# A stage between two loops dissolved: keys fetched earlier, own tokens' receptance and gate moved into the last tile of a states loop

### What is the reference?

```python
def mix(i):                       # token shift both ways
    return h + d_prev * mu[0, i] + d_next * mu[1, i]
r = mix(0) @ w_rkv[0];  k = mix(1) @ w_rkv[1];  v = mix(2) @ w_rkv[2]
xw, xa, xg = mix(3), mix(4), mix(5)
decay, a_gate = ...               # from tanh(xw @ w1) @ w2 and (xa @ a1) @ a2
g = sigmoid(xg @ g1) @ g2
y = wkv7_scan(r, decay, k_dir, v, -kk, b_dir)   # both directions, a 64x64 state per head
out = (groupnorm(y) + bonus) * g @ w_o
```

### What was edited?

`windows` is removed. Its parts go to three places. The 14 key gathers are issued by GpSimd in `mix_project`, after the scatter of the second value round, into the memory of the first layer's activations, once every mixed input has been formed. `states` takes the rest: gathers, own-token inputs on VectorE and weight loads while tile 6 is merged and tile 7 prepared; the hidden product of the gate and seven of eight receptance tiles in the last tile's merges; the eighth, the gate products and their copies among the last links. Buffers are shared so that all fits: receptance weights lie over the keys, gathered rows over work buffers of the tiles. Some copies go from ScalarE to VectorE, and the wide mixing instructions become one per 128 features. The diff, cut to its core:

```diff
@@ mix_project, queue of SyncE @@
+                sp.dma_start(fetch[:, :], io["gather"]).then_inc(s_fetch, 16)
...
-                sp.wait_ge(s_pick, BLOCKS + 1)
-                sp.dma_start(scr["own_rstd"], own_rstd[:, :]).then_inc(s_hid, 16)
+                    if r == len(rounds) - 3:
+                        sp.wait_ge(s_hid, 32)
+                        sp.wait_ge(s_pick, BLOCKS + 1)
+                        sp.dma_start(scr["own_rstd"], own_rstd[:, :]).then_inc(s_hid, 16)
@@ mix_project, GpSimd @@
+                def fetch_keys():
+
+                    pool.wait_ge(s_fetch, 16)
+                    pool.wait_ge(s_hid, 32)
+                    for i in range(RS):
+                        pool.wait_ge(s_st[i], 16 * (KEYS // RS))
+                    pool.wait_ge(s_y, 2 * len(steps))
+                    pool.wait_ge(s_pick, BLOCKS + 1)
+                    for n in range(NPOS):
+                        at = bass.IndirectOffsetOnAxis(fetch[:, G_POS + n:G_POS + n + 1], 0)
+                        pool.indirect_dma_start(kall[:, n, :, :].rearrange("p k t -> p (k t)"), None, scr["key"],
+                                                at).then_inc(s_key, 16)
+
                 pool.wait_ge(s_place, 16)
-                for r, (job, _hf, _part) in enumerate(rounds):
+                for r, (job, _hf, part) in enumerate(rounds):
                     if job == "v":
                         scatter(r)
+                        if r == len(rounds) - 4:
+                            fetch_keys()
                 old_sems.clear(pool)
+                pool.wait_ge(s_key, 16 * NPOS)
@@ the stage between the two is gone @@
-def windows(nc, sems, old_sems, io, scr, rows, kall, first, k_o, hn_o, wide_h, v_o, hid_o, r_o, g_o):
...
-def states(nc, sems, io, scr, kall):
+def states(nc, sems, old_sems, put_sems, io, scr, fetch, keys, first, k_o, hn_o, wide_h, v_o, hid_o, r_o, g_o):
...
@@ states, buffers @@
+        low = b.sb("low", [P, 2 * D])
+        w2, a2 = low[:, 0:D], low[:, D:2 * D]
+        once = b.sb("once", [P, EDGE * (KT * CH + LINE) + KT * RG + D])
+        bounds = np.cumsum([0, LEN, LEN, LEN, LEN, LEN, LEN, NPOS * (CH + 1)])
+        kk, sq, inv, sg, ag, reset, ep = (once[:, int(bounds[n]):int(bounds[n + 1])] for n in range(7))
...
+        vg, ve = low[:, 0:D], low[0:2, D:2 * D]
+        w0 = keys[:, 0:KT * D].rearrange("p (k n) -> p k n", k=KT)
+        g2a = keys[:, KT * D:KT * D + D]
...
+        r_bank = (pa[:, 0, :], pa[:, 1, :], pw[:, :])
+        g_bank = tuple(pg[:, n, :, :].rearrange("p c t -> p (c t)") for n in range(2)) + (pw[:, :],)
@@ states, queue of SyncE @@
+                def load_own():
+
+                    sp.wait_ge(s["dve"], V_N * KT)
+                    sp.dma_start(g1, io["g1"].rearrange("(k p) n -> p k n", p=P)).then_inc(s["g"], 16)
+                    sp.dma_start(g2a, io["g2"][0:P, :]).then_inc(s["g"], 16)
+                    sp.dma_start(g2b, io["g2"][P:RG, :]).then_inc(s["g"], 16)
+                    for q in range(QUARTERS):
+                        r = slice(q * D // QUARTERS, (q + 1) * D // QUARTERS)
+                        sp.dma_start(w0[:, q * KQ:(q + 1) * KQ, :],
+                                     io["w_rkv"][0, r, :].rearrange("(k p) n -> p k n", p=P)).then_inc(s["w0"], 16)
...
+                        sp.dma_start(own_rstd[:, :], scr["own_rstd"]).then_inc(s["wc"], 16)
+                        sp.dma_start(gain[:, :], io["mix_gain"]).then_inc(s["wc"], 16)
+                        for n, m in enumerate((0, 5)):
+                            sp.dma_start(mu[:, n, :, :], io["mu"][m]).then_inc(s["wc"], 16)
+                        sp.wait_ge(s["zero"], 1)
+                        sp.dma_start(scr["snap"][SNAPS], first[:, 0:KT, :]).then_inc(s["first"], 16)
+                        sp.wait_ge(s["first"], 16)
                     if mid:
                         send_blocks(i + 1)
+                        if i + 1 == KT - 1:
+                            load_own()
                         return_blocks(i + 1)
@@ states, GpSimd @@
+                    if i + 1 == KT - 1:
+
+                        pool.wait_ge(s["dve"], V_N * KT)
+                        for m in range(EDGE):
+                            gather(hg[:, m, :], "h", G_OWN + m, s_h)
...
                     if late:
                         values(i)
+                    if i + 1 == KT - 1:
+                        for m in range(EDGE):
+                            gather(kg[:, m, :], "key", G_OWN + m, s_own_key)
+                        gather(vg, "vrow", G_VALUE, s_value)
+                        gather(ve, "vrow", G_VALUE + 1, s_value)
...
+                old_sems.clear(pool)
@@ states, ScalarE @@
+                def own_values():
+
+                    act.wait_ge(s["turn"], 1)
+                    act.copy(v_o[:, :, 0:OWN].rearrange("p (a k) t -> p a k t", a=2),
+                             pa[:, :, :].rearrange("p a (k t) -> p a k t", t=P)).then_inc(s["v"], 1)
+                    act.copy(v_o[:, :, OWN:WIN], pw[:, 0:2 * KT].rearrange("p (k t) -> p k t", t=2)).then_inc(s["v"], 1)
+                    act.wait_ge(s["hid"], 1)
+                    act.activation(hida[:, :], g_bank[0][:, 0:WIN], ACT.Sigmoid).then_inc(s["soft"], 1)
+                    act.activation(hidb[:, :], g_bank[0][0:RG - P, WIN:2 * WIN], ACT.Sigmoid).then_inc(s["soft"], 1)
+
+                def own_keys():
+
+                    act.wait_ge(s_own_key, 16 * EDGE)
+                    tail = kg[:, EDGE - 1, :].rearrange("p (k t) -> p k t", t=CH)
+                    for dst, k0, k1 in ((k_o, 0, KT), (hid_o, KT, KT + 2)):
+                        for c, src in edges(kg, 1, k0, k1):
+                            act.copy(dst[:, :, c], src).then_inc(s["own"], 1)
+                        act.copy(dst[:, :, WIN - 1:WIN], tail[:, k0:k1, CH - 1:CH]).then_inc(s["own"], 1)
...
+                            if i == KT and n == 2:
+                                own_keys()
+                            if i == KT and n == 5:
+                                act.wait_ge(s["r"], 1)
+                                for dst, src in taken_out(r_o, r_bank):
+                                    act.copy(dst, src).then_inc(s["r_out"], 1)
+                            if i == KT and n == 12:
+                                act.wait_ge(s["gate"], 1)
+                                for dst, src in taken_out(g_o, g_bank):
+                                    act.copy(dst, src).then_inc(s["own"], 1)
...
                     steps(2, 3, 4, 5)
+                    if i == KT - 1:
+                        own_values()
@@ states, VectorE @@
+                def mix_own(n):
+
+                    dst, m = x[n], mu[:, n, :, :]
+                    for k in range(KT):
+                        dve.tensor_scalar(dst[:, k, :], hn_o[:, k, 1:WIN + 1], own[:, n, k:k + 1], None,
+                                          ALU.mult).then_inc(s_x[n], 1)
+                    for z in range(2):
+                        dve.wait_ge(s_x[n], KT * (z + 1))
+                        for k in range(KT):
+                            dve.scalar_tensor_tensor(dst[:, k, :], hn_o[:, k, 2 * z:2 * z + WIN], m[:, k, z:z + 1], dst[:, k, :],
+                                                     ALU.mult, ALU.add).then_inc(s_x[n], 1)
+
+                def own_inputs():
+
+                    dve.wait_ge(s["wc"], 64)
+                    dve.tensor_tensor(own[:, :, :], mu[:, :, :, 0], mu[:, :, :, 1], ALU.add).then_inc(s["wmu"], 1)
+                    dve.wait_ge(s["wmu"], 1)
+                    dve.tensor_scalar(own[:, :, :], own[:, :, :], -1.0, 1.0, ALU.mult, ALU.add).then_inc(s["wmu"], 1)
+                    dve.wait_ge(s_h, 16 * EDGE)
+                    for c, src in edges(hg, 2, 0, KT):
+                        dve.tensor_copy(wide_h[:, :, c], src).then_inc(s["wide"], 1)
+                    tail = hg[:, EDGE - 1, :].rearrange("p (k t) -> p k t", t=CH)
+                    dve.tensor_copy(wide_h[:, :, OWN + 2:OWN + 4], tail[:, :, 0:2]).then_inc(s["wide"], 1)
+                    dve.wait_ge(s["wide"], EDGE)
+                    for k in range(KT):
+                        dve.scalar_tensor_tensor(hn_o[:, k, :], wide_h[:, k, :], gain[:, k:k + 1], own_rstd[:, :], ALU.mult,
+                                                 ALU.mult).then_inc(s["hn"], 1)
+                    dve.wait_ge(s["hn"], KT)
+                    dve.wait_ge(s["wmu"], 2)
+                    mix_own(1)
...
                         some(mid, take, "L", i + 1, g)
+                    some(i == KT - 2, own_inputs)
...
                     some(late, operator, i, 2)
                     some(late, operator, i, 3)
+                    some(i == KT - 2, mix_own, 0)
@@ states, TensorE @@
+                def own_hidden():
+
+                    pe.wait_ge(s_value, 32)
+                    pe.wait_ge(s["act"], A_N * KT)
+                    for t in range(KT):
+                        f = slice(t * P, (t + 1) * P)
```

(150 more changed lines are left out.)

38 lines of the change are left out of this document (22 added, 16 removed).

### What does the profiler show before the change?

One profiled execution on the slowest core, in us unless ns is written; L12 is line 12 of the kernel. 1 busy time (PEld: TensorE's weight loads), 2 busy tenths in 40 slices (PEclk: granted clock), 3 DMA queues, 4 the chain that ended last, 5 costly groups with the idle time before them and its releaser, 6 DMA issues. The chain is left out here.

```text
span 2067.6 us, 30195 instructions; the slowest of 8 cores (2053.5 to 2067.6 us)
## 1 busy us (share of the span) xinstructions
PE 1732.8 (84%) x12797; PEld 1440.6 (70%) x12797; DVE 1028.5 (50%) x1502; ACT 651.6 (32%) x1050; POOL 426.9 (21%) x292
## 2 busy tenths in 40 slices
PE   2988899999999999986998574788888753697798
PEld 2776687888888887765787453566666642697797
DVE  6455335342534444368997023655555419733354
ACT  4224212221212212234565013344444433112233
POOL 2152322332223222200001232111111116300000
PEclk9898999999999999998999875777777765568799
DMA  6042201221022101234141261111111110113694
GB/s 183 21 134 61 61 15 47 61 62 41 21 62 61 56 10 57 83 71 121 33 102 53 68 232 36 19 20 24 24 24 24 42 41 20 35 18 117 206 304 152
DMA packets 193064, 146.05 MB, mean 71 GB/s; under 512 B 91823, under 2 KB 173871, under 8 KB 192930
## 3 DMA queue, kind: packets, MB, share of 16 engines
q1 hardware_dynamic: 187634, 126.42, 21.7%
q0 software_dynamic: 5296, 17.71, 2.6%
HBM read 124.10 MB, written 19.99 MB: 70 GB/s over the span
## 5 line engine op out<-in xcount | busy, mean ns | idle before, releaser
L109 PE MATMUL f_up<-l_x_hi,f_w_hi 128*128 128x512 f32 x704 | 281.5, 400 | 3.9 <-DVE f_t L902 3.9
L110 PE MATMUL f_up<-l_x_lo,f_w_hi 128*128 128x512 f32 x704 | 280.5, 398 | 0.0
L111 PE MATMUL f_up<-l_x_hi,f_w_lo 128*128 128x512 f32 x704 | 280.3, 398 | 0.0
L893 DVE TENSOR_TENSOR f_up<-f_up,l_rstd 128x1024 f32<-128x1024 f32 x44 | 54.1, 1230 | 283.7 <-PE f_up L111 283.7
L109 PEld LDWEIGHTS f_up<-l_x_hi,f_w_hi 128*128 128x128 f32 x704 | 133.6, 190 | 36.8 <-issue 4.5
L110 PEld LDWEIGHTS f_up<-l_x_lo,f_w_hi 128*128 128x128 f32 x704 | 133.7, 190 | 32.4 <-issue 0.2
L111 PEld LDWEIGHTS f_up<-l_x_hi,f_w_lo 128*128 128x128 f32 x704 | 133.6, 190 | 32.5
L109 PE MATMUL f_dn<-f_a_hi,f_wo_hi 128*128 128x512 f32 x352 | 140.0, 398 | 15.3 <-DVE l_h L916 8.5
L725 ACT ACTIVATE f_t<-f_up,l_taps 128x1024 f32<-128x1024 f32 x44 | 53.1, 1207 | 315.9 <-DVE f_up L893 315.9
L795 POOL TENSOR_TENSOR f_w_lo<-l_ff_w,f_w_hi 128x1024 fp32r<-128x1024 f32 x42 | 109.2, 2621 | 167.4 <-ACT f_w_hi L717 167.3
L110 PE MATMUL f_dn<-f_a_lo,f_wo_hi 128*128 128x512 f32 x352 | 139.0, 395 | 0.0
(11 more groups left out here) (555 smaller groups left out, 3632.6 us busy)
## 6 DMA issues: line engine op xcount, KB each, us to landing
l_ff_w<-ffn_in SPq DMA_DIRECT2D x44, 512.0 KB, 6.1
l_ff_w<-ffn_in SPq DMA_DIRECT2D x22, 1024.0 KB, 13.6
f_wo<-ffn_out SPq DMA_DIRECT2D x11, 1024.0 KB, 5.8
l_ff_wo<-ffn_out SPq DMA_DIRECT2D x11, 1024.0 KB, 14.5
l_mix_w<-w_rkv SPq DMA_DIRECT2D x10, 512.0 KB, 3.9
fn_x<-fnet_fold SPq DMA_DIRECT2D x8, 512.0 KB, 4.9
fn_xr<-x_feat SPq DMA_DIRECT2D x8, 512.0 KB, 3.9
scr_h<-l_h SPq DMA_DIRECT2D x8, 512.0 KB, 3.8
```

The lines of the kernel that those rows point to most:

```text
L109: pe.matmul(out, whi, xhi, start=first, stop=False)
L110: pe.matmul(out, whi, xlo, start=False, stop=False)
L111: return pe.matmul(out, wlo, xhi, start=False, stop=last)
L893: dve.tensor_tensor(flat, flat, rstd[:, :], ALU.mult).then_inc(s_scl, 1)
```

### How long did it take before?

| what | value |
|---|---|
| measured time, median of 3 | 2071.63 us |
| time of the profiled execution | 2069.3 us |
| span of its slowest core | 2067.6 us |
| PE / DVE / ACT / POOL busy | 84% / 50% / 32% / 21% |
| stretch 940 to 1100 us (`mix_project`): PE busy, granted clock | 138.3 of 160 us, 0.94 |
| stretch 1170 to 1190 us (`windows`): PE busy, granted clock | 0.0 of 20 us, 0.56 |
| stretch 1300 to 1650 us (`states`): PE busy, granted clock | 290.5 of 350 us, 0.74 |
| stretch 1650 to 1700 us (last links): PE busy, granted clock | 27.4 of 50 us, 0.67 |

### Faster or slower?

New time over old: 0.9946, so faster.

The kernel takes 2061.11 us against 2072.40 us, medians of 14 runs each; the ratio is 0.9946, with a 95% interval of 0.9922 to 0.9969. That is 11 us gained, 6 to 16 by the interval, where 28 were forecast.

What follows compares the result with a forecast made beforehand. The kernel was taken as bound, where the change acts, by the own-token stage, which does little arithmetic. Removing it saves 62 us, less 34 coming back (12, 17 and 5): 28 us gained, 2044 us predicted, range 2022 to 2062.

Steps and rivals of the forecast that it cites:

- 62 us would go between the mixing stage and the first tile: Own-token stage off the path: states stage starts behind the mixing stage's scatters at about 1180 us, removing about 62 us.
- the keys fit under the value rounds: Mixing stage: the keys land under the last value rounds, so the states stage should start right behind the scatters.
- VectorE's term: Last two tiles: own-input work in some sixty narrow instructions, first half ahead of next tile's substitution: plus 12 us, gather waits included.
- Some 25 us of TensorE work: Last two tiles and last links: receptance, gate, transposes and hidden product; perhaps 8 us fill idle time, plus 17 us.
- 5 us for ScalarE's copies: Last links: the copies moved into them, about 5 us, stand on ScalarE: plus 5 us.
- The rival: Last tile's block exchange: receptance weights and gathers hold up VectorE and inversion by 26.8 us twice; 2097 us, slower at 0.07.

### Why was the prediction right in its way and wrong in its size?

**The main cause.** The change makes the kernel 11 us faster (ratio 0.9946, interval 0.9922 to 0.9969) where 28 were forecast. In the traces the gain is 17.5 us, and what is missing there is TensorE's own-token products: they cost nearly their whole length in the place they were moved to, the chain of merges and links. The way from 17.5 to 11 stays open (below). From the last tile's first copy to the states loop's last snapshot the loop takes 39.1 us longer; on a typical core TensorE's busy time there grew by 37.5 us and its idle time by 1.2. Thinning those products in the changed kernel, with all copies, gathers and loads kept, took 22.3 us out of that stretch (91.1 to 68.8 us, median of eight cores), while TensorE's busy time in it fell by 23.8 us on a typical core. What gains is mostly that the keys are fetched under the last value rounds. Moving the own tokens' work, the larger part of the diff, is a wash by itself: with that work moved but the keys fetched behind the mixing stage, the kernel took 1.0003 of the time before (0.9988 to 1.0019), and the stretch from the mixing stage's last copy to the last snapshot was 525.5 us against 525.7.

**What was right.** That 62 us would go between the mixing stage and the first tile: 64.8 went (139.2 to 74.4 us). No row had shown when the loop would begin; ScalarE's first work in it came 12.9 us behind the mixing stage's last copy, where the forecast had put about 10. That the keys fit under the value rounds: gathered behind them, they cost 17.5 us (91.9 against 74.4). VectorE's term, forecast at 12 us, measured 8.6: the own-token inputs take 14.9 us where VectorE had waited 7.0 for the block exchange, and only the rest delays the inversion.

**The step that failed.** "Some 25 us of TensorE work, of which perhaps 8 fill idle time: plus 17." In the last tile and the lone links 39.1 us came back where this term and 5 us for ScalarE's copies had 22. Both of the term's numbers were wrong.
- The work is 42 us, not 25: on a typical core 7.4 for the transposes of values, 5.8 for the hidden product, 17.0 for receptance and 11.8 for the gate. Receptance and gate had been sized by ScalarE's rows, at 14.4 and 5.4 us, by how long that engine sat idle ahead of a copy. The 14.4 was no upper bound: on the core that the forecast had read TensorE's receptance products run from 1219.0 to 1234.0 us, 15.1 us, and begin before the ScalarE instruction that was taken for their start. The gate's 5.4 us was a wait that began only when ScalarE had finished another copy. The transposes and the hidden product were put at the remaining 5 us with no row at all. TensorE's own rows in the removed stage had the answer: 13.9 us for transposes and hidden product, 16.7 for receptance, 7.8 for the gate, together 38.4 on a typical core (stretch, its length, busy time of PE, PEld, DVE, ACT, POOL, TensorE clock, DMA share, GB/s):

```profile
1195.10:1209.00 13.90, 13.88 (x56) 11.15 (x56) 12.24 (x10) 2.37 (x3) 9.33 (x10) 0.54 1.00 320
1213.75:1230.40 16.65, 16.65 (x130) 16.65 (x130) 0.00 (x0) 1.94 (x8) 0.00 (x0) 0.87 0.30 121
1230.40:1238.20 7.80, 7.76 (x33) 5.31 (x31) 0.00 (x0) 1.09 (x3) 0.00 (x0) 0.81 0.00 0
```

- On balance no idle time was filled. From the last tile's first copy to the last snapshot TensorE was idle for 19.2 us before and 20.4 after. Among the links its gaps are waits for ScalarE's copy of the link before, mostly 0.7 to 1.1 us each. Blocks of 4 to 13 us in TensorE's order don't fit into such gaps, and each holds up the next link. That the stretch grew by 39 us and not by 42 is because the rest of TensorE's work there took 4.5 us less, at a granted clock of 0.88 instead of 0.80 in the last tile.
- Part of the 42 us is the clock, which has two levels here, 1.2 and 2.4 GHz (0.50 and 1.00). After the change it was 0.50 during the value transposes, 1.00 among the merges and 0.50 during the gate products in the lone links:

```profile
1588.00:1596.00 8.00, 8.00 (x29) 5.96 (x30) 0.00 (x0) 0.26 (x1) 0.00 (x0) 0.50 0.16 14
1602.00:1615.00 13.00, 12.51 (x202) 11.87 (x204) 0.00 (x0) 5.15 (x15) 0.00 (x0) 1.00 0.01 3
1652.00:1661.00 9.00, 8.85 (x28) 5.89 (x27) 0.00 (x0) 0.44 (x3) 0.00 (x0) 0.50 0.01 2
```

  With the last receptance tile and three quarters of the gate moved from the links to the merges the same gate instructions took 275 ns in the median instead of 505, and the stretch fell from 91.1 to 85.4 us. The Trainium skill, in "TensorE: Matmul & The Clock Gate", section "Part 1: The HAM clock gate", says that the throttled state is the default and that activity releases it. The trace agrees in part: the clock is 1.00 in the merges, but it stayed at 0.50 while the gate products, behind sparse links, kept TensorE busy for 8.85 of 9.00 us.

The 5 us for ScalarE's copies weren't measured alone. In one core's timeline these copies stand between the links for some 4 us; since TensorE's idle time grew by only 1.2, the blocks must have filled about 3 us of gaps rather than 8 (an estimate from these two numbers). With the products thinned 16.8 us of the stretch's growth remain (68.8 against 52.0), for the transposes, the rest of the products and the copies together; on a typical core 13.8 of its 16.2 are TensorE's busy time.

**The rival.** Weight loads and gathers beside the last tile's block exchange were feared to cost 54 us. Without the 4 MB of receptance weights the step from tile 6 to tile 7 took 46.6 us instead of 48.0 on the typical core, and the last stretch 91.3 instead of 91.1. VectorE waited 3.4 us for the gathered activations. On single cores it stays open. Two of eight took 53 us for that step with the load, and none more than 47.9 without, but on those two it was mostly a lower granted clock: 0.62 instead of 0.71, and 39.3 us instead of 34.8 for the same instructions. What the load had to do with that isn't shown. In the mixing stage the key gathers do disturb single cores: it took 233 to 237 us on 9 of 36 cores with the gathers beside the value rounds, and 229 to 231 on all eight with the gathers behind them, as before the change.

**How the gain depends on both parts.** With the keys fetched early and the own-token stage left where it was the kernel gained 7 us (ratio 0.9965, 0.9940 to 0.9990; 9 to 10 us in the traces, which have 515.6). That stage still waited 22.2 us for its other gathers, beside the weights. With both parts the traces gain 17.5 us, so that the move, worth nothing alone, adds some 7 us once the keys are early; in the timed ratios the two intervals overlap. The likely reason, read from that wait and tested by no run of its own, is that it takes those other waits off the path.

**What stays open.** The typical core's trace gains 17.5 us up to the last snapshot and the timed ratio says 11, with an interval of 6 to 16. In the profiled execution two of eight cores are late by 4 to 5 us in two places each, and among them the slowest. Over all executions such cores explain little of the difference. The slowest core lay 12.2 us behind the median core after the change (mean of 11 executions), and 11.8 and 8.9 before it (11 and 9 executions, of the later comparisons), so its lag grew by at most some 3 us; the median core itself gained about 15 us (2046.1 against 2060.9 and 2060.7). Why TensorE stands still beside the key gathers, with no wait named, and why single cores get a lower clock, is open too.

### What carries over to other kernels?

Size the work that is to be moved from the rows of the engine that does it; another engine's wait for it begins late and is too short. A gap in a chain of short dependent steps is no room for a block longer than the gap: compare the idle time of the stretch before and after, and expect a block in the issue order to cost its whole length, at the clock of the place where it lands. When a stage is dissolved, look at what it waits for before what it computes: here hiding the fetch of the keys was most of the gain, and the arithmetic moved alone cost as much in its new place as in the old one.

### What did the runs show of the hardware?

Narrow products are not cheap. In the value transposes on TensorE, at the granted clock of 0.50, instructions of two columns took 358 ns each in the median, and transposes of 128 columns 476 ns; eight groups of one transpose and two of the narrow ones took 0.92 us each, 7.4 us in all.

Transfers can slow TensorE on some cores and not on others, with no wait for an operand in the profile. While the 14 key gathers kept the DMA engines about 85% busy, 9 of 36 cores lost 3 to 8 us in two rounds, with gaps of about 1 us between products; none of the 16 cores without gathers there did.

The granted clock differs from core to core within one execution by more than many changes are worth. In the profile after the change cores 1 and 4 had mean clocks of 0.850 and 0.866 and spans of 2067.8 and 2044.2 us, with the same code; in one step of the loop 0.62 instead of 0.71 went with 4.5 us more for the same 632 instructions. A gain of 5.6 us in one stretch, plain in the traces of the kernel with moved products, can't be seen in its timed ratio.
